# A hybrid attention and linear-attention block on 8 cores: the order tables of all five engines laid out anew

## The chip, the cores and the metric

The kernel runs on the eight cores of one Trainium2 chip, four to a die. The metric is the device time of the slowest core. Before the change the median of three runs is 686.66 us (685.78 to 690.22). A core has TensorE (PE: matmuls and transposes), VectorE (DVE), ScalarE (ACT), GpSimd (POOL) and SyncE (SP, which issues all transfers here). Each engine works through its own list of instructions in order, and the lists meet only at semaphores.

## The reference

One decoder block over 4096 rows of 1024 columns, as numpy-like code with the shapes cut away:

```
h = rms_norm(x, g_in);  proj = h @ w_in
qa, ka, va, za, qb, kb, vb, zb, a_lr, gate_a, gate_b = split(proj)
oa = sliding_window_attention(rope(qa), rope(ka), va, sinks) * silu(za);   ya = oa @ w_out_a
log_a = log_sigmoid(a_lr @ w_alpha_up + b_alpha) / 16
ob = gated_linear_attention(qb, kb, vb, log_a)          # a state carried over all earlier rows
ob = rms_norm_per_head(ob) * g_gla_norm * silu(zb);      yb = ob @ w_out_b
merged = sigmoid(gate_a) * ya + sigmoid(gate_b) * yb
out = rms_norm(x + merged @ w_o, g_final)
```

## The kernel before

**Tiling.** Each core owns 512 rows, four blocks of 128, and sees the up to 28 blocks ahead of them (blocks of zeros where there are fewer). All cores run the same program. Products of full precision are made of three float16 passes (high by high, high by low, low by high): eight k-tiles times three passes give 24 matmuls for one block by one chunk of 512 weight columns.

**First pass (to about 376 us).** For each of 32 blocks `n`, ScalarE squares the rows (`x:n`, L694), VectorE and ScalarE make the reciprocal root (`r0`, `r1`, `r2`), ScalarE writes the high half and VectorE the low half of the float16 split (both called `s:n`, L704 and L920). Own blocks and the block just ahead of them are turned by TensorE (`t`), the others by a transfer (`dt:n`). For each of 28 earlier blocks TensorE runs a chain of short steps: `k:n` projects the keys and the 16 columns of the forget gate (24 matmuls of 272 columns, L449), ScalarE copies them (`kev:n`), VectorE splits the gate columns (`ar:n`, L938 to L943), `a:n` turns them (L796), `z:n` makes the gate logits (L803), `c:n` sums the log decays (L813, L818), and `m:n` adds the block into the state (12 matmuls of 512 columns, L827). Between these stand the own blocks' projections `u:c,t` of chunk c, and `uh`, the same for the block ahead. VectorE's `silu:t,i` and `ang:i` (rotary angles, 9 or more small linked operations each; `ang:4` on ScalarE loads two tables and makes sines) and GpSimd's `rope`, `l`, `c` fill in.

**Weights.** Every chunk c of 14 is loaded in quarters (`wl:c,q`) into one staging buffer, squared by ScalarE (`wq:c,0`, `wq:c,1`, L393), summed by TensorE (`wr:c`, L402), given its scale by VectorE (`ws:c`), and split in quarters `wh:c,0..3` by three engines: ScalarE the high half (L418), VectorE the other high half and most of the low (L421, L429), GpSimd two low tiles (L438, L441). The next chunk's load waits until all of chunk c is split.

**Second pass (from 376 us).** Gates (`g:c,t` on TensorE, chunks 6 to 9), attention and linear attention of block t: `T:t` turns queries and keys, `Te:t` copies them (ScalarE high, VectorE low and the gate rows `aT`, L1677), `Z:t` (L1462) and `S:t` the logits and scores, `Zv`, `Zx`, `zsum` the decays, `Sm`, `Sx` the softmax, `fac:t` the decayed queries and keys, `GS`, `P`, `GO`, `V`, `KT`, `INC` the products. `Go:t`, `n0`, `n1`, `n2`, `n3`, `n4`, `n5`, `n6` norm and split the result of block t: `n0:t` is L1799, `n2:t` ends in L1803, `n3:t` is GpSimd's L1226. `y:j,t` are the two branch projections (chunks 10, 11), `ye:j,t` their merge (two of L1837 on VectorE), `sp:t` the split of the merged rows (L1844 to L1850), `tm:t` and `tme:t` its turn and copy (L1823), `f:j,t` the last projection (chunks 12, 13), `end:t` the final norm and store.

**Order.** Nothing decides the order at run time. Two sets of tables, `FIRST_ORDER` and `ORDER`, hold for each engine the list of its steps; five loops (`for key in FIRST_ORDER["VECTOR"]`, L880, and their like at L572, L626, L682, L758; for the second pass L1165, L1194, L1272, L1407, L1601) issue them one after the other with their waits. A step that waits holds up everything behind it on its engine. The PSUM banks that `u`, `g`, `y`, `f` and `wr` take are dealt out in TensorE's order (`Slots`).

Of the kernel before, what the change touches and what calls it, by code (L numbers as in the profile page):

```python
# [87 lines left out]
class Slots:  # L88
# [26 lines left out]
    def waits(self, s_fill, s_emp):  # L115
# [38 lines left out]
        ue:2,1 wq:3,0 c:4 zx:5 kev:6 wq:3,1 s:12 r1:13 c:5 wh:3,0 wh:3,1 wh:3,2 x:14 zx:6 wh:3,3 x:15 kev:7 s:13 kev:8
        x:16 c:6 ue:2,3 r1:14 x:17 s:14 zx:7 silu:0,1 zx:8 wq:4,0 c:7 r1:15 x:18 r1:16 kev:9 wq:4,1 ue:3,1 silu:0,3
        wh:4,0 c:8 kev:10 s:15 wh:4,1 zx:9 s:16 wh:4,2 x:19 r1:17 wh:4,3 r1:18 silu:1,1 c:9 r1:19 zx:10 kev:11 c:10
        ue:3,3 silu:1,3 zx:11 x:20 s:17 s:18 kev:12 wq:5,0 x:21 wq:5,1 s:19 zx:12 ue:4,1 c:11 x:22 kev:13 r1:20 silu:2,1
        wh:5,0 wh:5,1 c:12 zx:13 s:20 r1:21 kev:14 wh:5,2 x:23 x:24 c:13 zx:14 kev:15 silu:2,3 s:21 r1:22 r1:23 c:14
# [1 line left out]
        x:27 zx:18 kev:19 c:18 x:28 r1:26 ue:4,3 zx:19 kev:20 r1:27 s:26 c:19 x:29 r1:28 kev:21 zx:20 c:20 zx:21 s:27  # L160
        kev:22 s:28 c:21 wq:6,0 x:30 wq:6,1 r1:29 r1:30 zx:22 kev:23 s:29 s:30 zx:23 wh:6,0 c:22 x:31 kev:24 wh:6,1
        kev:25 r1:31 wh:6,2 ue:5,1 silu:3,1 c:23 zx:24 wh:6,3 s:31 zx:25 c:24 kev:26 ue:5,3 zx:26 kev:27 c:25 c:26 zx:27
        silu:3,3 c:27""",
    "VECTOR": """
# [1763 lines left out]
```

## Time and profile before

| what | before |
|---|---|
| median of 3 runs | 686.66 us |
| profiled execution | 682.32 us |
| its longest span (core 7) | 680.6 us |
| its shortest span (core 1) | 673.6 us |
| PE busy, core 7 | 568.3 us (84%), 3365 matmuls |
| DVE busy | 453.3 us (67%) |
| ACT busy | 393.6 us (58%) |
| POOL busy | 269.9 us (40%) |

The span runs from the first to the last instruction of the slowest core; 1.7 us of the execution lie outside it. A matmul that is counted as busy can be slow: the column PEclk is the granted TensorE clock as a share of full speed (1.00 is the level of 2.4 GHz, 0.50 that of 1.2 GHz; a stretch that holds both has a mean between). "Idle before" in a row of a timeline is how long the engine stood still ahead of the instruction, and the name behind the arrow is the operation that ended it.

### The profile page before, as it was taken

The page shows a single profiled execution, that of the slowest core. Times are in us where ns is not written, and L with a number is a line of the kernel's source. Part 1 is how long each engine was busy: PE and PEld are TensorE (multiplying, and loading weights), DVE is VectorE, ACT ScalarE, POOL GpSimd, SP SyncE. Part 2 cuts the span into 40 slices and gives each one's busy share as a digit, 9 for nine tenths or more (in the row PEclk, how much of TensorE's full clock was granted, in tenths as well). Part 3 has the DMA queues.
Part 4 walks back from the last instruction along what each step waited for, and adds up shares of the span by engine and source line. Part 5 has one row for each costly group of instructions (what it writes and reads, how often), then busy time and mean ns, then how long its engine had stood idle before and what let it go on. Part 6 is the DMA issues. An engine that isn't in the chain of part 4 may idle for free. (4 is left out here: it accounts for less than half of the span.)

```text
span 680.6 us, 10182 instructions; the slowest of 8 cores (673.6 to 680.6 us)
## 1 busy us (share of the span) xinstructions
PE 568.3 (84%) x3365; PEld 319.5 (47%) x3365; DVE 453.3 (67%) x1098; ACT 393.6 (58%) x953; POOL 269.9 (40%) x315
## 2 busy tenths in 40 slices
...
GB/s 221 186 97 141 107 185 32 217 63 219 30 63 185 112 137 93 132 139 159 98 32 125 0 8 118 1 124 0 1 125 2 123 32 32 124 1 212 6 32 92
DMA packets 71169, 64.77 MB, mean 95 GB/s; under 512 B 58598, under 2 KB 58700, under 8 KB 71116
## 3 DMA queue, kind: packets, MB, share of 16 engines
...
## 5 line engine op out<-in xcount | busy, mean ns | idle before, releaser
L449 PE MATMUL bank<-wbuf,hTo 128*128 128x512 f16 x1152 | 268.0, 392 | 7.8 <-POOL wbuf L441 3.4
L449 PEld LDWEIGHTS bank<-wbuf,hTo 128*128 128x128 f16 x1152 | 114.2, 101 | 148.6 <-issue 30.1
L438 POOL TENSOR_SCALAR stage<-stage,wgi 128x512 f32<-128x512 f32 x26 | 49.2, 1893 | 107.7 <-DVE wbuf L421 100.9
L449 PE MATMUL bank<-wkey,hTr 128*128 128x272 f16 x648 | 80.4, 281 | 3.9 <-DVE zs L953 3.6
L827 PE MATMUL bank<-x,kw 128*128 128x512 f16 x336 | 78.8, 385 | 2.7 <-POOL kw L675 2.7
L449 PEld LDWEIGHTS bank<-wkey,hTr 128*128 128x128 f16 x648 | 62.9, 98 | 19.9 <-issue 6.8
L429 DVE SCALAR_TENSOR_TENSOR wbuf<-stage,wgi,wbuf 128x512 f16<-128x512 f32 x72 | 66.0, 944 | 6.0 <-ACT wbuf L418 1.3
L661 POOL CAST la<-la 128x256 f16<-128x256 f32 x28 | 16.9, 603 | 121.0 <-DVE la L960 121.0
L704 ACT ACTIVATE x<-xin,rstd 128x1024 f16<-128x1024 f32 x32 | 36.6, 1145 | 26.4 <-PE bank L827 13.8
L827 PEld LDWEIGHTS bank<-x,kw 128*128 128x128 f16 x336 | 32.6, 99 | 39.9 <-POOL kw L675 4.5
L393 ACT ACTIVATE wbuf<-stage,gain_in 128x512 f16<-128x512 f32 x64 | 45.2, 712 | 5.0 <-DMA stage<-w_chunks 5.0
L418 ACT ACTIVATE wbuf<-stage,wgi 128x512 f16<-128x512 f32 x48 | 32.7, 712 | 24.8 <-DVE wgi L411 20.4
L920 DVE SCALAR_TENSOR_TENSOR x<-xin,rstd,x 128x1024 f16<-128x1024 f32 x32 | 42.4, 1327 | 4.9 <-ACT x L704 4.7
L938 DVE TENSOR_TENSOR alr<-alr,a 128x16 f32<-128x16 f32 x28 | 6.7, 238 | 47.1 <-ACT kpre L729 47.0
L694 ACT ACTIVATE junk<-xin 128x1024 f16<-128x1024 f32 x32 | 33.6, 1049 | 7.3 <-DMA xin<-x_blocks 7.0
L670 POOL TENSOR_TENSOR kw<-kpre,ek 128x256 f32<-128x256 f32 x28 | 23.7, 846 | 35.4 <-ACT ek L739 35.2
L421 DVE TENSOR_SCALAR wbuf<-stage,wgi 128x512 f16<-128x512 f32 x48 | 32.2, 671 | 2.0 <-PE bank L449 1.8
L739 ACT ACTIVATE ek<-bank 128x256 f32<-128x256 f32 x28 | 10.5, 377 | 37.6 <-PE bank L818 37.6
L441 POOL TENSOR_TENSOR wbuf<-stage,wbuf 128x512 f16<-128x512 f32 x24 | 29.5, 1228 | 2.0
L960 DVE SCALAR_TENSOR_TENSOR la<-spn,zs 128x256 f32<-128x256 f32 x28 | 13.8, 491 | 24.1 <-ACT spn L735 24.1
L449 PE MATMUL bank<-work,hTo 128*128 128x512 f16 x96 | 25.9, 436 | 3.4 <-issue 2.0
L724 ACT ACTIVATE alr<-bank,wscale 128x16 f32<-128x16 f32 x28 | 7.5, 267 | 31.1 <-PE bank L449 31.1
...
## 6 DMA issues: line engine op xcount, KB each, us to landing
...
hTr<-x SPq DMA_TRANSPOSE x27, 4.4
up<-kw SPq DMA_DIRECT2D x3, 8.5 KB
```

Source lines behind the costliest of these rows:

```text
L393: last = act.activation(dump[k], raw(c)[:, k, :], ACT.Square, scale=gains(c)[:, k:k + 1], accum_out=wsq[:, c, k:k + 1])
L418: eng.activation(w[:, 0, k, :], raw(c)[:, k, :], ACT.Copy, scale=wgi[:, c, k:k + 1]).then_inc(s_whi[0], 1)
L421: eng.tensor_scalar(w[:, 0, k, :], raw(c)[:, k, :], wgi[:, c, k:k + 1], None, ALU.mult).then_inc(s_whi[1], 1)
L429: last = dve.scalar_tensor_tensor(w[:, 1, k, :], raw(c)[:, k, :], wgi[:, c, k:k + 1], w[:, 0, k, :], ALU.mult, ALU.subtract)
L438: pool.tensor_scalar(raw(c)[:, k, :], raw(c)[:, k, :], wgi[:, c, k:k + 1], None, ALU.mult).then_inc(s_wps, 1)
L441: pool.tensor_tensor(w[:, 1, k, :], raw(c)[:, k, :], w[:, 0, k, :], ALU.subtract).then_inc(s_wlo[1], 1)
L449: last = pe.matmul(o, lhs[:, l, k0 + k, :], rhs[:, r, k0 + k, cols], start=k == n == 0, stop=k == kn - 1 and n == 2)
L670: pool.tensor_tensor(kw[:, :], kpre[n % 3][:, :], ek[n % 2][:, :], ALU.mult).then_inc(s_kw, 1)
L694: act.activation(junk[:, :], xin[n % XR][:, :], ACT.Square, accum_out=ss[:, i]).then_inc(s_xss, 1)
L704: act.activation(x16[n % X16R][:, 0, :], xin[n % XR][:, :], ACT.Copy, scale=rstd[:, i]).then_inc(s_xhi, 1)
L827: last = pe.matmul(bank[4 + 2 * p + half][:, :], kw16[n % 2][:, l, p * P:(p + 1) * P], xs[:, r, half * 512:(half + 1) * 512], start=n == i ...
L920: dve.scalar_tensor_tensor(x16[n % X16R][:, 1, :], xin[n % XR][:, :], rstd[:, i], x16[n % X16R][:, 0, :], ALU.mult, ALU.subtract).then_inc ...
```

## The change

Only the tables change: the same steps stand on the same engines in another order. Against the old tables, 19 of 95 steps of the first pass change their place relative to their neighbours on SyncE, 20 of 177 on TensorE, 127 of 249 on ScalarE, 114 of 274 on VectorE and 26 of 79 on GpSimd; in the second pass 11 of 84 on TensorE, 56 of 144 on ScalarE, 48 of 156 on VectorE, 12 of 54 on GpSimd and 2 of 32 on SyncE. Every wait stays tied to its step. The lines that the text below speaks of:

```diff
 FIRST_ORDER = {
     "SYNC": """
-        xl:0 wl:0,0 wl:0,1 wl:0,2 pos:0 wl:0,3 al:0 xl:1 xl:2 cst:0 xl:3 xl:4 xl:5 wl:1,0 wl:1,1 wl:1,2 wl:1,3 xl:6 up:0
-        xl:7 xl:8 xl:9 dt:5 wl:2,0 wl:2,1 wl:2,2 dt:6 dt:7 wl:2,3 xl:11 dt:8 xl:10 xl:12 xl:13 xl:14 dt:9 dt:10 wl:3,0
...
+        xl:0 wl:0,0 wl:0,1 wl:0,2 wl:0,3 al:0 pos:0 xl:1 xl:2 xl:3 xl:4 wl:1,0 wl:1,1 xl:5 wl:1,2 cst:0 xl:6 xl:7 wl:1,3
+        up:0 xl:8 xl:9 dt:5 wl:2,0 wl:2,1 dt:6 wl:2,2 wl:2,3 dt:7 xl:11 xl:10 xl:12 dt:8 xl:13 dt:9 xl:14 dt:10 xl:15
...
     "TENSOR": """
-        c:1 k:3 m:1 a:3 wr:2 u:1,2 z:3 c:2 k:4 u:1,3 a:4 c:3 z:4 uh:0,0 m:2 k:5 u:2,0 a:5 u:2,1 z:5 c:4 k:6 m:3 a:6 m:4
...
+        c:1 k:3 m:1 a:3 c:2 wr:2 z:3 u:1,2 k:4 u:1,3 a:4 uh:0,0 z:4 m:2 c:3 k:5 u:2,0 a:5 c:4 z:5 m:3 k:6 u:2,1 a:6 m:4
...
     "SCALAR": """
-        x:0 r1:0 wq:0,0 s:0 wq:0,1 te:0 wh:0,0 wh:0,1 x:1 wh:0,2 r1:1 wh:0,3 s:1 x:2 r1:2 ue:0,0 te:1 x:3 s:2 x:4 r1:3
...
-        zx:15 wh:5,3 s:22 x:25 ang:4 kev:16 x:26 c:15 zx:16 s:23 kev:17 r1:24 r1:25 c:16 zx:17 s:24 kev:18 c:17 s:25
...
+        x:0 r1:0 s:0 wq:0,0 wq:0,1 x:1 te:0 wh:0,0 r1:1 wh:0,1 wh:0,2 x:2 wh:0,3 s:1 x:3 r1:2 x:4 ue:0,0 te:1 r1:3 s:2
...
+        r1:23 s:22 kev:16 r1:24 s:23 c:15 zx:16 kev:17 ang:4 r1:25 c:16 zx:17 x:26 s:24 kev:18 c:17 s:25 zx:18 kev:19
...
     "VECTOR": """
-        r0:0 r2:0 s:0 ang:0 te:0 ws:0 wh:0,0 wh:0,1 r0:1 wh:0,2 r2:1 wh:0,3 s:1 r0:2 ang:1 te:1 r2:2 ang:2 r0:3 s:2 r2:3
-        ue:0,1 te:2 r0:4 ang:3 s:3 up:0 r2:4 te:3 r0:5 ang:4 s:4 r2:5 ue:0,3 te:4 ws:1 wh:1,0 wh:1,1 wh:1,2 s:5 wh:1,3
...
-        r0:9 r2:9 a:3 z:3 s:9 r0:10 l:3 wh:2,0 wh:2,1 r2:10 ar:4 r0:11 wh:2,2 a:4 r2:11 r0:12 z:4 ue:1,3 s:10 ar:5
...
-        ue:3,2 a:9 z:9 ws:4 ar:10 s:15 wh:4,0 a:10 r0:17 r0:18 r2:16 silu:1,0 wh:4,1 r0:19 r2:17 l:9 z:10 wh:4,2 r2:18
-        wh:4,3 silu:1,2 l:10 s:16 ar:11 a:11 z:11 l:11 ue:4,0 ar:12 r0:20 r2:19 a:12 s:17 s:18 r0:21 z:12 l:12 ar:13
...
+        r0:0 r2:0 s:0 ang:0 te:0 ang:1 ws:0 r0:1 wh:0,0 wh:0,1 wh:0,2 r2:1 wh:0,3 r0:2 s:1 ang:2 r0:3 te:1 r2:2 r2:3
+        ang:3 s:2 ue:0,1 te:2 r0:4 up:0 s:3 r2:4 te:3 ang:4 s:4 ue:0,3 r0:5 te:4 ws:1 r2:5 wh:1,0 wh:1,1 wh:1,2 s:5
...
+        l:2 ar:3 a:3 r0:10 r0:11 ws:2 z:3 r2:10 wh:2,0 wh:2,1 s:9 ar:4 a:4 r0:12 l:3 s:10 z:4 ue:1,3 r2:11 l:4 wh:2,2
...
+        ar:9 r2:17 silu:1,0 l:8 a:9 z:9 ue:3,2 ws:4 ar:10 s:15 l:9 wh:4,0 wh:4,1 a:10 r0:18 r0:19 silu:1,2 wh:4,2 z:10
+        s:16 l:10 ar:11 wh:4,3 a:11 z:11 l:11 r2:18 silu:2,0 s:17 ue:4,0 ar:12 a:12 z:12 s:18 ws:5 r0:20 r2:19 l:12
...
 ORDER = {
     "TENSOR": """
-        g:6,0 g:6,1 stt:0 wr:7 stp:0 T:-1 g:6,2 T:0 g:6,3 Z:0 S:0 g:7,0 g:7,1 wr:8 GS:0 P:0 GO:0 g:7,2 KT:0 V:0 T:1
...
+        g:6,0 g:6,1 stt:0 wr:7 stp:0 T:-1 T:0 g:6,2 g:6,3 Z:0 S:0 g:7,0 g:7,1 wr:8 GS:0 KT:0 P:0 GO:0 g:7,2 V:0 INC:0
...
     "SCALAR": """
-        sthi:0 wq:7,0 wq:7,1 gc:6,0 ste:0 gx:6,0 wh:7,0 wh:7,1 gs:6,0 wh:7,2 Te:-1 wh:7,3 Te:0 gx:6,1 gc:6,2 wq:8,0 Sp:0
-        Zx:0 wq:8,1 E:0 gc:7,0 Sx:0 gx:6,2 gs:6,1 wh:8,0 gs:6,2 Pe:0 Go:0 wh:8,1 gx:6,3 wh:8,2 Ke:0 gs:6,3 gx:7,0 gc:7,2
...
-        Pe:3 toe:2 wq:11,1 wh:11,0 wh:11,1 wh:11,2 wh:11,3 Go:3 n1:3 n5:3 wq:12,0 sp:0 wq:12,1 toe:3 wh:12,0 wh:12,1
...
+        wq:7,0 sthi:0 gc:6,0 wq:7,1 ste:0 gx:6,0 wh:7,0 wh:7,1 wh:7,2 wh:7,3 Te:-1 gc:6,2 Te:0 gx:6,1 Zx:0 gs:6,0 Sp:0
+        wq:8,0 E:0 gc:7,0 wq:8,1 Sx:0 gx:6,2 gs:6,1 Pe:0 wh:8,0 wh:8,1 wh:8,2 wh:8,3 Ke:0 gx:6,3 Go:0 gs:6,2 gc:7,2
...
+        wq:11,0 Pe:3 wq:11,1 toe:2 Go:3 wh:11,0 wh:11,1 n1:3 wh:11,2 wh:11,3 n5:3 wq:12,0 sp:0 wq:12,1 toe:3 wh:12,0
...
     "VECTOR": """
-        st0:0 stlo:0 init:0 ste:0 gl:6,0 gc:6,1 ws:7 wh:7,0 wh:7,1 wh:7,2 stv:0 wh:7,3 Te:-1 gl:6,1 Te:0 gc:6,3 Zv:0
-        zsum:0 Sm:0 fac:0 gc:7,1 Gm:0 gl:6,2 ws:8 wh:8,0 Pe:0 Pm:0 wh:8,1 gl:6,3 Sd:0 Ve:0 wh:8,2 gl:7,0 Iu:0 n0:0
-        wh:8,3 Te:1 gl:7,1 gc:7,3 Zv:1 zsum:1 Sm:1 gl:7,2 n2:0 fac:1 gc:8,1 Gm:1 Pe:1 n4:0 Pm:1 Sd:1 ws:9 wh:9,0 n6:0
...
-        gc:9,1 toe:0 Pe:2 Pm:2 n4:1 Gm:2 ws:10 n6:1 wh:10,0 wh:10,1 wh:10,2 wh:10,3 n0:2 Sd:2 Ve:2 gl:9,0 Te:3 gc:9,3
...
-        Sd:3 Ve:3 wh:11,0 wh:11,1 wh:11,2 wh:11,3 n0:3 ye:0,2 n2:3 n4:3 ye:1,0 n6:3 sp:0 ye:1,1 ye:1,2 ws:12 toe:3
-        wh:12,0 sp:1 tme:0 wh:12,1 wh:12,2 wh:12,3 ye:0,3 sp:2 ye:1,3 tme:1 fe:0,0 fe:0,1 tme:2 sp:3 ws:13 fe:0,2 tme:3
...
+        st0:0 init:0 stlo:0 ste:0 gc:6,1 ws:7 gl:6,0 wh:7,0 wh:7,1 wh:7,2 Te:-1 wh:7,3 stv:0 Te:0 Zv:0 zsum:0 Sm:0
+        gc:6,3 fac:0 Gm:0 gc:7,1 Sd:0 gl:6,1 ws:8 Pe:0 Pm:0 wh:8,0 gl:6,2 wh:8,1 n0:0 gl:6,3 Ve:0 Iu:0 wh:8,2 Te:1
+        wh:8,3 gl:7,0 Zv:1 gc:7,3 gl:7,1 zsum:1 Sm:1 gl:7,2 n2:0 fac:1 n4:0 Pe:1 gl:7,3 Sd:1 Pm:1 gc:8,1 Gm:1 ws:9
...
+        gc:9,1 gl:8,2 toe:0 Gm:2 n4:1 Pm:2 ws:10 Sd:2 n6:1 wh:10,0 gl:8,3 wh:10,1 wh:10,2 Ve:2 Iu:2 gl:9,0 Te:3 wh:10,3
+        gc:9,3 gl:9,1 Sm:3 Zv:3 gl:9,2 n0:2 gl:9,3 n2:2 ye:0,0 toe:1 zsum:3 n4:2 fac:3 n6:2 ye:0,1 Gm:3 Pe:3 toe:2 Pm:3
+        ws:11 Sd:3 n0:3 wh:11,0 wh:11,1 wh:11,2 Ve:3 wh:11,3 n2:3 ye:0,2 n4:3 ye:1,0 n6:3 sp:0 ye:1,1 ye:1,2 ws:12 toe:3
+        wh:12,0 wh:12,1 wh:12,2 wh:12,3 sp:1 tme:0 ye:0,3 ye:1,3 tme:1 sp:2 fe:0,0 fe:0,1 tme:2 sp:3 ws:13 fe:0,2 tme:3
...
     "SYNC": """
-        wl:11,3 xo:0 xo:1 wl:12,0 wl:12,1 wl:12,2 wl:12,3 wl:13,0 wl:13,1 wl:13,2 wl:13,3 xo:2 xo:3 end:0 end:1 end:2
+        wl:11,3 wl:12,0 wl:12,1 wl:12,2 wl:12,3 xo:0 xo:1 wl:13,0 wl:13,1 wl:13,2 wl:13,3 xo:2 xo:3 end:0 end:1 end:2
```

## Rows read from the trace of the kernel before

**Rows 1.** Spans and mean granted TensorE clock of single cores.
```profile
core 1: 673.6 us, clock 0.951
...
core 4: 679.2 us, clock 0.916
...
core 7: 680.6 us, clock 0.935
```

**Rows 2.** Busy time by stretch, core 7 (us, PE, PEld, DVE, ACT, POOL, PEclk, DMA, GB/s).
```profile
0.00:60.00 60.00, 32.19 (x228) 20.89 (x229) 40.76 (x131) 39.85 (x87) 13.22 (x33) 0.95 0.55 154
60.00:376.00 316.00, 281.86 (x1641) 158.87 (x1639) 174.01 (x447) 172.28 (x416) 143.88 (x198) 0.98 0.49 120
...
440.00:600.00 160.00, 128.17 (x803) 74.19 (x802) 142.12 (x305) 107.47 (x279) 62.99 (x43) 0.90 0.18 60
```

**Rows 3.** The same view in stretches of 5 us, core 7.
```profile
100.00:105.00 5.00, 1.66 (x8) 0.93 (x9) 4.69 (x13) 1.45 (x3) 4.46 (x4) 0.66 0.00 0
...
210.00:215.00 5.00, 4.62 (x15) 1.87 (x16) 2.05 (x3) 3.96 (x8) 3.18 (x6) 0.66 0.99 276
...
655.00:660.00 5.00, 5.00 (x21) 2.08 (x20) 2.07 (x9) 1.85 (x5) 1.27 (x1) 0.81 0.11 44
```

**Rows 4.** TensorE in order of time, 60 to 270 us (start, us, what, [idle before <-releaser]).
```profile
102.25 0.35 PE L796 MATMUL bank<-ident_b,a 128*102 128x128 bf16 x1 [2.93 <-DVE a L943]
...
104.75 4.60 PE L449 MATMUL bank<-wbuf,hT_halo 128*128 128x256 f16 x24
...
208.44 0.26 PE L796 MATMUL bank<-ident_b,a 128*102 128x128 bf16 x1 [2.25 <-DVE a L943]
...
210.38 4.45 PE L827 MATMUL bank<-x,kw 128*128 128x512 f16 x12 [1.07 <-POOL kw L675]
...
217.44 2.75 PE L827 MATMUL bank<-x,kw 128*128 128x512 f16 x12
...
265.00 0.26 PE L796 MATMUL bank<-ident_b,a 128*102 128x128 bf16 x1 [2.03 <-DVE a L943]
```

**Rows 5.** VectorE and ScalarE in order of time ahead of the idle at 102 us.
```profile
94.12 0.15 DVE L914 TENSOR_SCALAR var<-ss 128x1 f32<-128x1 f32 x1 [1.55 <-ACT junk L694]
...
92.94 1.06 ACT L694 ACTIVATE junk<-xin 128x1024 f16<-128x1024 f32 x1 [1.01 <-DMA xin<-x_blocks]
```

**Rows 6.** VectorE and ScalarE ahead of the idle at 208 and at 265 us.
```profile
202.55 2.11 DVE L429 SCALAR_TENSOR_TENSOR wbuf<-stage,wgi,wbuf 128x512 f16<-128x512 f32 x2
...
260.60 1.28 ACT L751 ACT_TABLE_LOAD   x1
```

**Rows 7.** First 60 us: VectorE in order of time, and the positions' load (last: us to landing).
```profile
13.26 1.28 DVE L920 SCALAR_TENSOR_TENSOR x<-xin,rstd,x 128x1024 f16<-128x1024 f32 x1 [3.12 <-ACT x L704]
...
pos_i<-positions SPq DMA_DIRECT2D x1, 2.5 KB, 9.5
```

**Rows 8.** TensorE and VectorE in order of time, 396 to 420 us.
```profile
410.02 0.68 PE L1462 MATMUL bank<-aT,wal 16*128 16x128 f32 x4 [2.53 <-DVE aT L1677]
...
417.25 0.42 DVE L1718 SCALAR_TENSOR_TENSOR work<-work 128x256 f32<-128x256 f32 x1 [3.80 <-ACT work L1337]
```

**Rows 9.** VectorE, GpSimd and TensorE in order of time, 575 to 600 us.
```profile
579.75 0.15 DVE L1799 TENSOR_SCALAR var<-ss 128x4 f32<-128x4 f32 x1
...
580.90 0.74 DVE L1837 SCALAR_TENSOR_TENSOR tb<-bank,ysc,sg 128x512 f32<-128x512 f32 x1
...
583.12 2.35 POOL L1226 TENSOR_TENSOR brn<-brn,proj 128x1024 f32<-128x1024 f32 x1 [3.84 <-DVE brn L1803]
...
598.73 0.57 PE L402 MATMUL bank<-wsq,gain_one 128*128 128x8 f32 x2 [6.92 <-ACT work L393]
```

**Rows 10.** VectorE and TensorE in order of time, 600 to 640 us.
```profile
620.50 1.28 DVE L1850 SCALAR_TENSOR_TENSOR o<-merged,ginv,o 128x1024 f16<-128x1024 f32 x1 [1.29 <-ACT o L1384]
...
623.45 0.68 DVE L1823 COPY hTo<-bank 128x1024 f16<-128x1024 f16 x1
...
624.23 6.46 PE L449 MATMUL bank<-work,hTo 128*128 128x512 f16 x24 [1.98 <-issue]
```

More of the change, by code:

```diff
@@ L154 @@
[L154 to L158, printed above, removed]
@@ L159 @@
-        zx:15 wh:5,3 s:22 x:25 ang:4 kev:16 x:26 c:15 zx:16 s:23 kev:17 r1:24 r1:25 c:16 zx:17 s:24 kev:18 c:17 s:25
[L160 to L163, printed above, removed]
```

80 lines of the change are left out of this document (44 added, 36 removed).

## The prediction

> **What bounds the kernel now.** I read the cores first: their spans differ by 7.0 us, and the longest is not the one with the lowest clock [rows 1]. Then core 7's busy time by stretch [rows 2]. From 60 to 376 us TensorE works 282 of 316 us while VectorE works 174: this stretch is paced by TensorE, and its 34 us of idle time are what an order can win. From 440 to 600 us VectorE works 142 of 160 us: VectorE paces it, and TensorE's gaps follow. In the first 60 us no engine is full (32 and 41 of 60). Last the order of time on TensorE. Behind some idle stretches the clock falls: 0.66 on the mean of 100 to 105 us and of 210 to 215 us [rows 3], a mixture of the 1.2 and the 2.4 GHz level. TensorE had stood 2.93, and 2.25 and 1.07 us, before that [rows 4]. The price shows in one step at both levels: twelve matmuls of `m` take 4.45 us at 210.38 and 2.75 us at 217.44 [rows 4].
>
> **Part by part.** The number of steps and their durations stay, so every term is an idle stretch or slow matmuls that another order covers. Steps are found by counting: the L796 rows are `a:n` in turn.
>
> Start. `ang:1`, nine small linked operations, now stands before `ws:0`, and ScalarE does `s:0` before `wq:0,0`. VectorE idled 3.12 us waiting for just that `s:0` [rows 7], so the angles fill a hole, and they are gone from the busy time after it. Against it: `pos` is now issued behind `wl:0,3` and `al`; it takes 9.5 us to land [rows 7], and `ang:0`, with `te:0`, `ang:1` and `ws:0` queued behind it on VectorE, waits for it. A gain as large as the hole and a loss as large bound this. I take a gain of 1.0, as the late load costs less than the hole but eats most of it. The loads `xl:3`, `xl:4` now go ahead of `cst`, and `wl:1,3` waits behind `xl:7`; no row shows ScalarE waiting for either, so nothing.
>
> `a:4` at 102.25. It waits 2.93 us for `ar:4`, which stood behind `wh:2,0` and `wh:2,1` on VectorE. These were late because `r0:10` and `l:3` stood ahead: VectorE idled 1.55 us for the squares of `x:10`, and ScalarE idled 1.01 us for its load [rows 5]. Now `xl:10` is issued before `dt:8`, `x:10` and `x:11` are squared sooner, and `l:3` comes after `ar:4`. The idle 2.93 us go. `uh` runs behind it at 4.60 us [rows 4]; scaled like `m`, by 2.75/4.45, it takes 2.84, so 1.8 more. In all 4.7. If `r0:11`, now ahead of `ws:2`, meets a late load instead, nothing is won.
>
> `a:11` at 208.44. `ar:11` stood behind `wh:4,2`, `wh:4,3`, `silu:1,2`, `l:10` and `s:16`, all full of work (the split at 202.55 is part of it [rows 6]). Now `silu:1,0` and `l:9` are done earlier, in VectorE's slack of the blocks before, and `wh:4,3` follows `ar:11`. It removes 2.25 and 1.07 us of idle and 4.45 - 2.75 = 1.7 us of slow matmuls: 5.0. What is late next: `wh:4,3` itself, first used by `u:4,1` two blocks on. Lower bound 0.
>
> `a:16` at 265.00 waits 2.03 us because `kev:16` stood behind `ang:4` and its table load of 1.28 us [rows 6] (a second follows). `ang:4` now follows `kev:17`; behind it wait `c:16` and `zx:17`, and through these `m:16` and `c:17`, which come a block later. I take 2.0; two loads that reappear there, 2.6, are the bound on the other side.
>
> Second pass, start. `Z:0` waits 2.53 us for `aT` [rows 8], with one group `g:6,3` between `T:0` and it; now two groups stand there. VectorE idled 3.80 us for `Zx:0` [rows 8], which stood behind `wq:8,0` and its load; `Zx:0` now goes first. `GS:0` followed from that chain. I take 2.5, between 0 and 3.8.
>
> From 440 to 600 us. `Te:1`, `Te:3` come before one `wh`, `Pm:0` before `wh:8,0`, `Iu:2` before `Te:3`. That closes gaps on TensorE, but VectorE's work stays, and it has only 160 - 142 = 18 us free [rows 2]. I take 2.0, from a loss of 2 to a gain of 6.
>
> `n3:3`. In [rows 9] `n0:3` runs at 579.75, behind all of `wh:11`, and `n2:3` only after the merge `ye:0,2` that ends at 581.64; GpSimd's `n3:3` starts at 583.12. From it the chain goes over `n4:3`, `n6:3`, `sp:0` and `wq:12,1` to TensorE's idle 6.92 us at 598.73. Now `Go:3` and `n0:3` precede `wh:11`, and `n2:3` precedes `ye:0,2`: 581.64 - 579.90 = 1.7 us. `Ve:3` moves behind three quarters, and `y:1,0` waits for it; what that costs falls into the 6.92 us.
>
> Tail. `f:0,1` waits 1.98 us at 624.23 for `tme:1`, which VectorE did at 623.45, behind `sp:2` and its wait for ScalarE (620.50 [rows 10]). Now `tme:1` precedes `sp:2`: 2.0. `sp:2` then ends later, but within `f:0,1`'s 6.46 us. `xo:0`, `xo:1` behind `wl:12` on SyncE delay rows needed only by `fe`: nothing.
>
> The sum is 1.0 + 4.7 + 5.0 + 2.0 + 2.5 + 2.0 + 1.7 + 2.0 = 20.9 us. I take two thirds of it, 14 us. These are core 7's gaps; core 1 is 7.0 us shorter [rows 1], has less of them to lose, and the metric is the slowest core. And a gap closed lets the next dependence show. The Trainium skill, "TensorE: Matmul & The Clock Gate", part 1, says that the ramp penalty is under 1% of a typical span, and that the number of slow matmuls varies from run to run. By it the clock's part of the sum (1.8 + 1.7 us) is all noise, and the sum would be 17.4.
>
> **The rivals.** *The first pass gives nothing.* A wait removed at 102, 208 or 265 us comes back as another, or the clock falls elsewhere. For it: gaps of 1.07 us and more are everywhere around `a` and `m` [rows 4]. Against it: each idle there has one visible cause that its table removes. Then the last four terms remain: 2.5 + 2.0 + 1.7 + 2.0 = 8.2, two thirds 5.5, and the time is 681.
>
> *A lower clock from denser work, slower.* In the tail core 7 gets 0.81 over a full stretch [rows 3], neither of the two levels, and core 4's mean over its span is 0.916 [rows 1]. If the denser first pass brought that on already there, its 282 busy us would cost 282 x (1/0.81 - 1) = 66 us for all of it. To lose my 14 us and 1% more takes 21 us, a third of the stretch, so it decides if 0.81 begins before about 275 us; from just there the time is about 694. Against it: the clock of 60 to 376 us is 0.98 now [rows 2], with TensorE 89% busy, and a few per cent more work is little. Core 4, with the lowest clock, is not the slowest. The Trainium skill (same page and part) tells of a peak-current limiter that holds a die at 13/16 once three of its cores run dense matmuls; by that rule the denser program trips it sooner, and 13/16 is the 0.81 of the row.
>
> **How the numbers follow.** The profiled execution took 682.32 us, 1.7 more than its span, and the median is 686.66, a factor of 1.0064. So 680.6 - 14 + 1.7 = 668.3, times 1.0064 = 673 us. About 1%, 6.9 us, is what a measurement of this kernel can tell from no change. Chances: the forecast 0.66 (its own range 664 to 679), nothing from the first pass 0.25, the lower clock 0.09. The range takes in the full sum with the outer bounds of the start and of VectorE's stretch (20.9 + 2.1 + 4.0 = 27.0, which gives 660) and the second case with a loss at the start (681 + 3.1 = 684): 660 to 685. Faster by over 1% 0.66, within 1% 0.25, slower 0.09.
>
> **What would show it.** In the changed trace: no idle of 2 us or more ahead of the fifth, twelfth and seventeenth L796 row, and 2.75 us for the `m` at 210 us; the second pass (first L1638) beginning some 8 us sooner than 376 us; L1462 for `Z:0` without 2.5 us of idle; L1226 for block 3 within 1.6 us of the last `wh:11` split; no idle before `f:0,1`. Mean clock of the first pass 0.99. I am wrong if the second pass begins at 374 us or later, if VectorE's stretch of 160 us grows, or if 0.81 shows before 376 us.

## The result: 643.0 us, a gain three times the forecast

The changed kernel takes **643.03 us** (median of 4 runs, 642.63 to 646.92) against 686.61 us before: ratio 0.938, interval 0.934 to 0.941. That is 43.6 us less, where 14 was forecast and 660 us was the lower end of the range. Its profiled execution took 642.70 us, so the two profiled executions differ by 39.6 us; the other 4 us lie in the kernel before, whose profiled execution (682.32 us) was a quick one. In some executions one die runs at a lower clock than the other and the time is some per cent longer: ratios and their intervals leave these out, medians are those of all executions.

The spans of the cores, and busy time by pass. Columns of the second and third view: stretch and its length, busy us of TensorE, its weight loads, VectorE, ScalarE and GpSimd (with instructions), granted TensorE clock, DMA share, GB/s. First pass and second pass of core 0, the slowest:

```profile
core 0: 641.0 us, clock 0.923
...
core 2: 626.2 us, clock 0.970
...
core 7: 639.1 us, clock 0.931
...
core 0: us, PE busy (x) PEld busy (x) DVE busy (x) ACT busy (x) POOL busy (x), PEclk, DMA share, GB/s
0.00:350.00 350.00, 307.29 (x1868) 178.46 (x1868) 221.47 (x578) 213.16 (x503) 163.22 (x231) 0.99 0.55 130
350.00:641.00 291.00, 262.37 (x1497) 141.35 (x1497) 233.69 (x520) 182.01 (x450) 111.60 (x84) 0.85 0.21 66
```

The same of core 7, the slowest, in the kernel before:

```profile
0.00:376.50 376.50, 314.23 (x1868) 179.78 (x1869) 214.76 (x578) 212.13 (x503) 157.13 (x232) 0.97 0.50 125
376.50:680.60 304.10, 254.10 (x1497) 139.77 (x1497) 238.52 (x520) 181.47 (x450) 112.75 (x84) 0.89 0.17 58
```

The first pass is 26.5 us shorter: TensorE idles 42.7 us in it instead of 62.3 and is busy 6.9 us less, because fewer of its matmuls run slow. The second is 13.1 us shorter, and its row tells a second story. TensorE idles 21 us less, but it is busy 8.3 us *more*, at a clock of 0.85 instead of 0.89. Core 2, at a mean clock of 0.970, ended 15 us before core 0.

The rows that answer to those of before, on TensorE's order of time (start us, busy us, engine, line, operation, output <- inputs, shapes, count, and idle time before it with its releaser). First `a:4` and `uh`, then the neighbourhood of `a:11`, then `a:16`:

```profile
97.47 0.22 PE L796 MATMUL bank<-ident_b,a 128*102 128x128 bf16 x1
97.53 2.78 PE L449 MATMUL bank<-wbuf,hT_halo 128*128 128x256 f16 x24
...
185.47 4.05 PE L449 MATMUL bank<-wbuf,hTo 128*128 128x512 f16 x18
192.02 1.47 PE L449 MATMUL bank<-wbuf,hTo 128*128 128x512 f16 x6 [2.50 <-DVE wbuf L429]
193.32 0.22 PE L796 MATMUL bank<-ident_b,a 128*102 128x128 bf16 x1
...
193.98 2.76 PE L827 MATMUL bank<-x,kw 128*128 128x512 f16 x12
...
244.40 0.22 PE L796 MATMUL bank<-ident_b,a 128*102 128x128 bf16 x1
```

The waits of 2.93, 2.25 and 2.03 us of [rows 4] are gone, `uh` takes 2.78 us instead of 4.60, and `m` behind `a:11` takes 2.76 instead of 4.45. But a new wait of 2.50 us stands inside `u:4,0`: it needs `wh:4,3`, the very split that was moved behind `ar:11`.

To see where the rest came from I took the same steps on TensorE in both traces and compared the time from one to the next (slowest core of each, us):

| from .. to | before | after | shorter by | forecast |
|---|---|---|---|---|
| start .. `k:1` | 61.6 | 60.4 | 1.2 | 1.0 |
| `k:1` .. `k:4` | 29.6 | 29.1 | 0.5 | no term |
| `k:4` .. `k:5` (`a:4`, `uh`) | 20.6 | 13.8 | 6.8 | 4.7 |
| `k:5` .. `k:10` | 70.4 | 64.2 | 6.2 | no term |
| `k:10` .. `k:13` (`a:11`) | 44.0 | 41.5 | 2.5 | 5.0 |
| `k:13` .. `k:16` | 31.3 | 30.0 | 1.3 | no term |
| `k:16` .. `k:18` (`a:16`) | 18.5 | 14.3 | 4.2 | 2.0 |
| `k:18` .. `g:6,0` | 100.5 | 96.8 | 3.7 | no term |
| `g:6,0` .. `g:7,3` (start of the second pass) | 64.8 | 61.3 | 3.5 | 2.5 |
| `g:7,3` .. `y:1,2` (VectorE's stretch) | 145.1 | 142.9 | 2.2 | 2.0 |
| `y:1,2` .. `y:1,3` (`n3:3`) | 22.0 | 16.4 | 5.6 | 1.7 |
| `y:1,3` .. end (tail) | 64.8 | 62.8 | 2.0 | 2.0 |

The stretches with a term of their own gave 28.0 us where the terms say 20.9. Four stretches without a term gave 11.7. No stretch grew. The sum has to be the difference of the two spans, 39.6 us, whatever caused it: that the gain of a stretch comes from the tables of that same stretch is what the experiments have to show, and for two stretches it turns out not to be so.

### The profile page after: what moved, and what is told of

The parts are those of the page before. It is cut to its first block and busy times, and to the rows that moved or that the text cites. A ratio compares the mean times of both kernels' runs of the same rounds, so it can differ in the third digit from the quotient of the medians.

```text
span 641.0 us, 10182 instructions; the slowest of 8 cores (626.2 to 641.0 us)
## 1 busy us (share of the span) xinstructions
PE 569.7 (89%) x3365; PEld 319.8 (50%) x3365; DVE 455.2 (71%) x1098; ACT 395.2 (62%) x953; POOL 274.8 (43%) x315
## 5 line engine op out<-in xcount | busy, mean ns | idle before, releaser
L449 PE MATMUL bank<-wbuf,hTo 128*128 128x512 f16 x1152 | 278.3, 403 | 10.5 <-DVE wbuf L429 3.5
L449 PEld LDWEIGHTS bank<-wbuf,hTo 128*128 128x128 f16 x1152 | 116.7, 103 | 158.9 <-issue 63.9
L438 POOL TENSOR_SCALAR stage<-stage,wgi 128x512 f32<-128x512 f32 x26 | 50.3, 1936 | 80.5 <-DVE wbuf L421 74.5
L827 PE MATMUL bank<-x,kw 128*128 128x512 f16 x336 | 77.1, 379 | 2.8 <-POOL kw L675 2.8
L429 DVE SCALAR_TENSOR_TENSOR wbuf<-stage,wgi,wbuf 128x512 f16<-128x512 f32 x72 | 64.7, 925 | 8.9 <-ACT wbuf L418 4.4
L661 POOL CAST la<-la 128x256 f16<-128x256 f32 x28 | 14.0, 500 | 75.9 <-DVE la L960 70.7
L670 POOL TENSOR_TENSOR kw<-kpre,ek 128x256 f32<-128x256 f32 x28 | 24.2, 865 | 45.8 <-ACT ek L739 45.8
L441 POOL TENSOR_TENSOR wbuf<-stage,wbuf 128x512 f16<-128x512 f32 x24 | 30.1, 1253 | 2.0
L733 ACT ACTIVATE spn<-spn 128x256 f32<-128x256 f32 x28 | 11.6, 414 | 29.2 <-DVE spn L955 29.1
L938 DVE TENSOR_TENSOR alr<-alr,a 128x16 f32<-128x16 f32 x28 | 9.5, 340 | 27.0 <-ACT kpre L729 27.0
L675 POOL TENSOR_TENSOR kw<-kw,kw 128x256 f16<-128x256 f32 x28 | 24.9, 890 | 2.2
L739 ACT ACTIVATE ek<-bank 128x256 f32<-128x256 f32 x28 | 10.6, 377 | 24.5 <-PE bank L818 24.2
```

Of the source, the lines that this page charges most:

```text
L429: last = dve.scalar_tensor_tensor(w[:, 1, k, :], raw(c)[:, k, :], wgi[:, c, k:k + 1], w[:, 0, k, :], ALU.mult, ALU.subtract)
L438: pool.tensor_scalar(raw(c)[:, k, :], raw(c)[:, k, :], wgi[:, c, k:k + 1], None, ALU.mult).then_inc(s_wps, 1)
L441: pool.tensor_tensor(w[:, 1, k, :], raw(c)[:, k, :], w[:, 0, k, :], ALU.subtract).then_inc(s_wlo[1], 1)
L449: last = pe.matmul(o, lhs[:, l, k0 + k, :], rhs[:, r, k0 + k, cols], start=k == n == 0, stop=k == kn - 1 and n == 2)
L675: pool.tensor_tensor(kw16[n % 2][:, 1, :], kw[:, :], kw16[n % 2][:, 0, :], ALU.subtract).then_inc(s_kw, 1)
L827: last = pe.matmul(bank[4 + 2 * p + half][:, :], kw16[n % 2][:, l, p * P:(p + 1) * P], xs[:, r, half * 512:(half + 1) * 512], start=n == i ...
```

## The experiments

Two theories were put against each other. **SUM**: a wait that is closed stays closed to the end, all the small ones included, and nothing is to be taken off. **DISCOUNT**, the prediction's: only the named waits count, and a third comes back. A third question came with the traces: what the lower clock does. Most kernels are mixtures of the two sets of tables: the order of before up to a step of TensorE, the new order from there up to a second step, then what is left in the order of before. Their tables are wrapped otherwise, so that line numbers of e1 to e8 are one or two higher. The kernel before ran at 685.7 to 687.4 us beside them.

**e1_first, e2_second: one pass new, the other as before.**

```diff
 FIRST_ORDER = {            # e1_first: all five tables new
 ORDER = {                  # e2_second: all five tables new
```

> The tables of the first pass new, those of the second pass as before. Theory SUM (a wait that is closed stays closed, on every core, and nothing is to be taken off): the first pass of the changed kernel was 24.9 us shorter on core 0 and 20.4 us on core 1, so about 24 us: 662.5 us. Theory DISCOUNT (the prediction's: the next dependence takes a third back, and only the waits named in it count, 1.0 + 4.7 + 5.0 + 2.0 = 12.7): 8.5 us, 678 us. If the lower clock (0.81) answers to the denser first pass alone, TensorE shows it before 450 us here on at least three cores of a die.

> The tables of the second pass new, those of the first pass as before. SUM: what is left of 43.6 after the first pass, 19 us: 667 us; on cores whose clock stays above 0.95 in the second pass it is 24 us shorter than before, on cores at 0.81 about 13. DISCOUNT (the prediction's 8.2 of named waits, two thirds): 5.5 us, 681 us. If the lower clock needs both passes dense, no core shows 0.81 over 20 us before 560 us and the gain is 24 us: 662 us.

Measured: 657.6 us (ratio 0.957, interval 0.955 to 0.959) with the first pass new, and 667.5 us (median; the profiled execution took 662.8) with the second. DISCOUNT with its 678 and 681 is out. The first pass gives even more than SUM's 24: 28.8 us. A reason that fits is in the cores. With old tables the first pass ended between 368.9 and 376.2 us on the eight cores of the kernel before, and as late as 378.7 on those of e2_second; with new ones it ended between 345.3 and 349.6 us in e1_first. The time is that of the slowest core, and the new tables draw the cores together. In e2_second the second pass of all eight cores took 273 to 275 us (to the last matmul) against 297 to 301 before, with mean clocks over the whole span of 0.952 to 0.968, so some 23 us; that is what the new tables of the second pass give where the clock holds. The gains of the two, 28.8 and 24 (its two shortest executions took 661.9 and 662.8 us), make 53 us, 9 more than the changed kernel's 43.6. The clock fits that: no core of these two profiles shows 0.81 (mean clock from 450 to 580 us: 0.86 to 0.92), while six cores of the changed kernel were at 0.81 from 480 to 500 us, and its other two, cores 2 and 3, ended at 626.2 and 631.4 us.

**e3_a4: the new order only between `a:3` and `u:2,0`.**

```diff
 TENSOR
-wr:2 u:1,2 z:3 c:2 k:4 u:1,3 a:4 c:3 z:4 uh:0,0 m:2
+c:2 wr:2 z:3 u:1,2 k:4 u:1,3 a:4 uh:0,0 z:4 m:2 c:3
 VECTOR
...
-r0:10 l:3 wh:2,0 wh:2,1 r2:10 ar:4
+ws:2 z:3 r2:10 wh:2,0 wh:2,1 s:9 ar:4 a:4 r0:12 l:3
```

> Kernel before, with the new order of all engines only between a:3 and u:2,0 (where a:4 waited 2.93 us and uh ran slow). SUM: TensorE's start of k:5 comes 6.8 us sooner after k:4 as in the changed kernel, and the whole 6.8 us are still there at the end: 679.8 us. DISCOUNT: 4.7 x 2/3 = 3.1 us, 683.5 us. Rival NOTHING (the wait comes back at the next a steps): 686.6 us, with TensorE late again by a:6 or k:8.

Measured: 682.1 us (0.992, interval 0.989 to 0.995), 4.3 us less in the medians. The interval, 3.4 to 7.6 us, still holds SUM's 6.8 and just leaves out DISCOUNT's 3.1. The profile says why it is less than 6.8:

```profile
89.68 0.61 PE L819 MATMUL bank<-la,triN 128*128 128x256 f16 x2 [2.64 <-POOL la L664]
...
104.75 0.22 PE L797 MATMUL bank<-ident_b,a 128*102 128x128 bf16 x1
104.80 2.78 PE L450 MATMUL bank<-wbuf,hT_halo 128*128 128x256 f16 x24
```

`a:4` no longer waits and `uh` is fast. But `c:2`, which the new order does before `u:1,2`, now waits 2.64 us for GpSimd's `l:2`: in the changed kernel the steps ahead of the seam have been reordered too, so that `l:2` is ready. From `k:1` to `k:4` the eight cores take 33.1 to 37.1 us here against 29.6 before, and from `k:4` to `k:5` 13.8 as in the changed kernel. A piece cut out of a new order has a price at its seam. So I asked the opposite:

**e7_undo_a4: the changed kernel with the old order put back between the same two steps.**

```diff
 TENSOR
-c:2 wr:2 z:3 u:1,2 k:4 u:1,3 a:4 uh:0,0 z:4 m:2 c:3
+wr:2 u:1,2 z:3 c:2 k:4 u:1,3 a:4 c:3 z:4 uh:0,0 m:2
```

> The changed kernel, with the order of before put back between a:3 and u:2,0 on all engines. SUM: the wait of a:4 comes back with the slow uh, 6.8 us: 649.8 us. From the run that made this change alone to the kernel before (4.3 us): 647.3 us. If the new tables behind it have slack that takes such a delay up: 643 us.

Measured: 649.0 us, 5.9 more than the changed kernel's 643.0; 649.8 was SUM's number. The two ran on different occasions, and the changed kernel run again later (e13_after, below) took 637.9 us, so that the closeness to 649.8 is in part luck. What holds is in the trace. `k:6` begins at 121.6 instead of 114.8 us and the second pass at 356.9 instead of 350.1: 6.8 us at both, 235 us apart. Nothing between the two takes the delay up. The rows of `a:4`, `z:4` and `uh`:

```profile
98.57 0.26 PE L798 MATMUL bank<-ident_b,a 128*102 128x128 bf16 x1 [0.31 <-DVE a L945]
...
100.86 0.28 PE L805 MATMUL bank<-up,aTp 102*128 102x256 bf16 x1 [1.60 <-DVE aTp L950]
101.07 4.45 PE L451 MATMUL bank<-wbuf,hT_halo 128*128 128x256 f16 x24
```

Idle time of 1.9 us in all, and the 24 matmuls behind it cost 4.45 instead of 2.78 us. Core 2 of before idled 1.25 and 1.63 us at the same two places and ran them in 2.78:

```profile
98.87 0.26 PE L796 MATMUL bank<-ident_b,a 128*102 128x128 bf16 x1 [1.25 <-DVE a L943]
...
101.19 0.28 PE L803 MATMUL bank<-up,aTp 102*128 102x256 bf16 x1 [1.63 <-DVE aTp L948]
101.40 2.78 PE L449 MATMUL bank<-wbuf,hT_halo 128*128 128x256 f16 x24
```

What decides is not the length of the idle time alone, and the runs don't settle it.

**e4_small: the new order only between `u:2,0` and `k:10`**, where the prediction had no term.

```diff
 TENSOR
-u:2,1 z:5 c:4 k:6 m:3 a:6 m:4 z:6 c:5 wr:3 k:7
+c:4 z:5 m:3 k:6 u:2,1 a:6 m:4 z:6 wr:3 c:5 k:7
...
```

> Kernel before, with the new order only between u:2,0 and k:10, a stretch for which the prediction had no term: its waits are of 0.3 to 2.1 us (a:6, k:8, k:6, k:7). SUM: 6.4 us less, 680.2 us. If only the waits that the prediction named count: 0, 686.6 us.

Measured: 679.6 us (0.989, interval 0.985 to 0.992), 6.8 us less. Tables for which I had no term are worth as much as the largest one I had. But most of it did not come from the waits of 0.3 to 2.1 us in that stretch: on the slowest core `k:10` stood only 1.5 us ahead, `k:12` 7.5 and `k:13` 5.6 us. With VectorE's work done earlier `a:11` waited 0.1 instead of 2.3 us, and the `m` behind it was not slow:

```profile
202.60 0.26 PE L797 MATMUL bank<-ident_b,a 128*102 128x128 bf16 x1
...
204.53 2.76 PE L828 MATMUL bank<-x,kw 128*128 128x512 f16 x12 [1.07 <-POOL kw L676]
```

From `k:10` to `k:13` it took 39.9 us instead of 44.0. The wait of `a:11`, which I had put down to the tables around it, was closed by those of the blocks ahead.

**e5_a11: the new order only between `a:9` and `k:13`.**

```diff
 VECTOR
-silu:0,2 l:8 r2:15 ue:3,2 a:9 z:9
+r0:17 silu:0,2 r2:15 r2:16 r2:17 silu:1,0 l:8 a:9 z:9
...
```

> Kernel before, with the new order only between a:9 and k:13, around a:11. SUM: in the changed kernel the lead of TensorE grew from 13.9 to 17.1 us over this stretch, since u:4,0 waited 2.5 us for the split wh:4,3 that was moved behind ar:11: 3.2 us, 683.2 us. If the prediction's 5.0 were there in full and its statement held that wh:4,3 is not needed before u:4,1: 681.4 us and no wait in front of or inside u:4,0. DISCOUNT: 3.3 us. NOTHING: 686.4 us.

Measured: 689.0 us, slower than before (1.004, interval 1.001 to 1.007), which none of the theories had. On the slowest core:

```profile
187.56 0.39 PE L804 MATMUL bank<-up,aTp 102*128 102x256 bf16 x1 [5.80 <-DVE aTp L949]
187.75 4.25 PE L828 MATMUL bank<-x,kw 128*128 128x512 f16 x12
```

`silu:1,0` and three `r2` steps stand ahead of `a:9` here, and `z:9` waits 5.80 us for it. In the changed kernel, whose blocks ahead are reordered too, `z:9` has no such wait. From `k:10` to `k:13` the stretch itself took 41.5 us, as in the changed kernel. So the term was good for 2.5 us, not 5.0, and not by these tables alone: together they cost time, and e4_small closed the wait without them.

**e6_ang4: one step moved on one engine.**

```diff
 SCALAR
-s:22 x:25 ang:4 kev:16 x:26 c:15 zx:16 s:23 kev:17 r1:24
+s:22 x:25 kev:16 x:26 c:15 zx:16 s:23 kev:17 ang:4 r1:24
```

> Kernel before, with one step moved on one engine: ang:4 behind kev:17 on ScalarE. SUM: a:16 loses its wait of 2.03 us, and c:15 and k:17 behind it (1.4 and 3.9 us before, 0.6 and 2.9 after) run fast: 2.0 to 3.8 us, 683 to 684.5 us. Rival: the two table loads come back in front of m:16 or c:17, 0 us, 686.4 us.

Measured: 683.0 us (0.997, interval 0.994 to 0.999), 2.7 us less. The slowest core of its profile:

```profile
263.02 0.22 PE L797 MATMUL bank<-ident_b,a 128*102 128x128 bf16 x1
...
264.45 2.94 PE L450 MATMUL bank<-wkey,hTr 128*128 128x272 f16 x24 [0.17 <-DVE zs L954]
268.06 2.76 PE L828 MATMUL bank<-x,kw 128*128 128x512 f16 x12 [0.67 <-POOL kw L676]
```

`a:16` begins 2.0 us sooner than in [rows 4], and `k:17`, at 2.94 us, is not slow (on core 7 of before it took 3.9). 0.67 us come back in front of `m:15`. The lead is 2.4 us at the start of the second pass. A step moved without a seam gave about what its row says (the interval is 0.5 to 4.0 us).

**e8_mid, e9_tail, e12_begin2: the second pass in three parts.**

```diff
 TENSOR                                        # e12_begin2: up to V:0
-g:6,2 T:0 g:6,3 Z:0 S:0 g:7,0 g:7,1 wr:8 GS:0 P:0 GO:0 g:7,2 KT:0
+T:0 g:6,2 g:6,3 Z:0 S:0 g:7,0 g:7,1 wr:8 GS:0 KT:0 P:0 GO:0 g:7,2
 VECTOR                                        # e8_mid: from T:1 to y:1,2
-ws:11 Sd:3 Ve:3 wh:11,0 wh:11,1 wh:11,2 wh:11,3 n0:3 ye:0,2 n2:3
+ws:11 Sd:3 n0:3 wh:11,0 wh:11,1 wh:11,2 Ve:3 wh:11,3 n2:3 ye:0,2
 VECTOR                                        # e9_tail: behind y:1,2
-sp:1 tme:0 wh:12,1 wh:12,2 wh:12,3 ye:0,3 sp:2 ye:1,3 tme:1
+wh:12,1 wh:12,2 wh:12,3 sp:1 tme:0 ye:0,3 ye:1,3 tme:1 sp:2
...
```

> Kernel before, with the new order only in the second pass from T:1 (439 us) to y:1,2. The prediction: VectorE paces this stretch, it has 18 of 160 us free, so 2 us: 684.4 us. SUM: from g:7,3 to y:1,2 the changed kernel's core 2, whose clock was 0.97, gained 9.8 us on core 1 of before: 677 us, with VectorE busy over 90% of the stretch.

> Kernel before, with the new order only behind the start of y:1,2 in the second pass: on VectorE the rest of wh:12 goes ahead of sp:1, tme:1 goes ahead of sp:2; ScalarE and GpSimd change places to match. The prediction's term for the tail is 2.0 us, and a closed wait has so far stayed closed: 684 us. SUM over a core with an undisturbed clock (f:0,1 waits 4.2 us on core 1 of before, f:1,0 2.1 us): up to 6 us, 680 us.

> Kernel before, with the new order only from the start of the second pass to V:0 (T:0 one group sooner, Zx:0 ahead of wq:8,0, KT:0 ahead of P:0). The prediction's term is 2.5 us; the changed kernel's lead grew from 26.4 us at g:6,0 to 30.0 us at g:7,3 on the cores shown, 3.6 us: 682.8 us.

Measured: e8_mid 677.7 us (0.986, interval 0.979 to 0.993, so 5 to 14 us less), e9_tail 679.3 (0.989, 0.987 to 0.992), e12_begin2 685.3 (0.999, 0.995 to 1.002: no difference that can be told, and SUM's 682.8 lies outside). e8_mid holds the reorder of `n3:3` too, which its expectation left out; the prediction's terms for it are 3.7 us, not 2. By stretches, on cores that were not at the lower clock: from `g:7,3` to `y:1,2` 136.7 us against 148.4, from there to `y:1,3` 17.3 against 22.1; the tail of e9_tail 53.8 against 61.8; the start of e12_begin2 61.3 against 64.5, of which the old middle gives 1.5 back (149.9).

VectorE does pace the middle. The same stretch, `g:7,3` to `y:1,2`, on core 1 of before and on core 2 of the changed kernel:

```profile
433.80:582.20 148.40, 120.48 (x759) 69.57 (x758) 129.88 (x280) 98.77 (x259) 58.27 (x40) 0.90 0.18 64
```

```profile
406.70:545.30 138.60, 117.74 (x761) 68.79 (x759) 131.48 (x291) 100.78 (x263) 62.44 (x44) 0.91 0.18 63
```

VectorE was busy 88% of it and is busy 95% now: its room shrank from 18.5 to 7.1 us, where I let the order win 2 us of the 18 that [rows 2] show.

The tail, `y:1,3` to the last matmul, depends on the clock. Core 7 of before, then core 0 and core 2 of the changed kernel:

```profile
608.40:673.20 64.80, 60.90 (x267) 26.65 (x265) 40.76 (x83) 22.11 (x48) 22.56 (x15) 0.81 0.24 81
```

```profile
570.80:633.60 62.80, 60.70 (x267) 26.72 (x265) 37.93 (x83) 23.84 (x50) 20.30 (x15) 0.81 0.27 83
...
562.60:618.80 56.20, 51.82 (x267) 24.73 (x265) 38.78 (x84) 23.44 (x50) 21.39 (x15) 0.97 0.23 85
```

At 0.81 TensorE is busy 61 us either way and the order wins just the 2.0 us of idle that [rows 10] show. A core at a higher clock has more idle time there: core 1 of before waited 4.23 us before `f:0,1` and 2.1 us in `f:1,0`, and it is such cores that gain 5.6 to 8.

**e10_start: the new order only up to `u:1,0`.**

```diff
 VECTOR
-ws:0 wh:0,0 wh:0,1 r0:1 wh:0,2 r2:1 wh:0,3 s:1 r0:2 ang:1 te:1
+ang:1 ws:0 r0:1 wh:0,0 wh:0,1 wh:0,2 r2:1 wh:0,3 r0:2 s:1 ang:2 r0:3 te:1
...
```

> Kernel before, with the new order only up to u:1,0 (the first 48 us: SyncE's loads, ang:1 ahead of ws:0, s:0 ahead of wq:0,0). The prediction's term is 1.0 us, between -3.1 and +3.1. SUM: t:0 begins 2.7 us sooner, k:0 only 1.0 us: 685.4 us. Rival: the late pos and cst loads cost more than the hole, above 687 us.

Measured: 683.9 us (0.996, interval 0.993 to 0.999): some 2.7 us. The profile's cores reach `k:1` at 58.1 to 60.6 us, before at 58.8 to 61.6, so about 1 us of it is seen there; the rest lies within the interval, 0.5 to 4.9 us.

**e11_wh43: the wait inside `u:4,0` closed, and e13 to e15 beside each other.** On VectorE:

```diff
-z:10 s:16 l:10 ar:11 wh:4,3 a:11
+z:10 wh:4,3 s:16 l:10 ar:11 a:11
```

> The changed kernel with one step moved on one engine: wh:4,3 from behind ar:11 to before s:16 on VectorE. Its wait of 2.50 us inside u:4,0 should go, ar:11 should end about 2 us later (191 us) than it did, which u:4,0 covers until 190.9. SUM: 2.0 to 2.3 us off the first pass, 641 us. Rival: later r2:18 and the transpose dt:16, now 3 us later, come back as a wait of k:16 or k:17: 643 us. Rival CLOCK: the first pass is shorter, but more cores fall to 0.81 in the second pass: 643 us or more.

Measured: 639.2 us in the median of seven executions, of which three took 630.2 to 630.9 us (ratio 0.922, interval 0.917 to 0.928). It looked like a gain of over ten from a wait of two. In the profile the wait in `u:4,0` is gone, and one of 1.49 us stands in front of `m:9`:

```profile
191.18 0.22 PE L796 MATMUL bank<-ident_b,a 128*102 128x128 bf16 x1
...
193.49 2.76 PE L827 MATMUL bank<-x,kw 128*128 128x512 f16 x12 [1.49 <-POOL kw L675]
```

From `k:10` to `k:13` it takes 39.5 us instead of 41.5. The rest is clock: all eight cores have a mean of 0.963 to 0.975, and their second pass took 273 to 274 us, against 283.5 on core 0 of the changed kernel and 273.4 on its core 2, at 0.970. So the changed kernel itself ran again, with this one and a third that also puts `c:9` ahead of `silu:1,3` on GpSimd.

```diff
-l:10 silu:1,3 c:9 c:10         # e15_wh43_c9 only, beside the move of wh:4,3
+l:10 c:9 silu:1,3 c:10
```

> The changed kernel itself once more, beside the two kernels below. Theory SHARED CLOCK: the 0.81 that four to six cores had in its second pass in every one of its first three runs (slowest span 641 us, while core 2 took 626.2 us at 0.97) is nothing that its tables bring on, but a state of the chip that comes and goes: some runs now end at 631 to 633 us with all cores above 0.96. Theory DENSITY: the 0.81 belongs to this program: 643 us again, no run under 638 us, while the kernel with wh:4,3 moved is under 632.

> The changed kernel with wh:4,3 ahead of s:16, once more. Undisturbed its first pass is 1.9 us shorter than the changed kernel's. SHARED CLOCK: 1 to 2 us below the undisturbed runs of the changed kernel beside it, about 631 us. DENSITY: 631 us in nearly all runs, 10 us below the changed kernel.

> As the kernel above, and on GpSimd c:9 ahead of silu:1,3. With wh:4,3 moved, m:9 waited 1.49 us for c:9, which ran behind silu:1,3 (2.5 us). SUM: that wait goes, 1.5 us below the kernel above, 629.5 us. Rival: silu:1,3, now later, delays c:10 and m:10: equal to the kernel above.

Measured: 637.9, 638.4 and 639.7 us, ratios 0.931, 0.930 and 0.931, each within 0.003. The three can't be told apart. The changed kernel itself is 5 us below its 643.0 of the first time, with the kernel before at 685.7 and 686.6 us. Neither theory had its numbers: no execution at 631 to 633 with all clocks above 0.96, executions of the changed kernel under 638 (634.9 the shortest), and no gap between the kernels. e11_wh43 and these three also ran on different chips (numbers 9 and 0), so what differs between them may be the time or the chip. Two executions of one and the same program, e11_wh43 (core 2) and e14_wh43_again (core 4), in the stretches 350 to 450, 450 to 560 and 560 to 620 us:

```profile
350.00:450.00 100.00, 91.23 (x610) 54.36 (x609) 81.43 (x194) 75.17 (x189) 34.46 (x28) 0.95 0.14 48
450.00:560.00 110.00, 89.69 (x588) 52.05 (x587) 102.87 (x221) 78.00 (x203) 48.93 (x33) 0.93 0.20 68
560.00:620.00 60.00, 56.52 (x292) 26.71 (x290) 44.36 (x90) 25.30 (x52) 26.12 (x18) 0.95 0.23 80
```

```profile
350.00:450.00 100.00, 91.40 (x609) 54.22 (x608) 81.66 (x182) 76.07 (x188) 36.83 (x26) 0.95 0.14 43
450.00:560.00 110.00, 99.12 (x579) 55.60 (x577) 101.36 (x224) 75.75 (x199) 46.69 (x33) 0.79 0.21 68
560.00:620.00 60.00, 57.78 (x256) 25.78 (x257) 39.92 (x75) 22.04 (x44) 23.67 (x16) 0.81 0.20 62
```

Alike up to 450 us; then one stays at 0.93 and the other falls to 0.79, and is busy 9 us more in 110. Second pass: 273 us here, 283.5 there. The first passes of e13, e14 and e15 ended at 345.0 to 348.9, 342.7 to 345.2 and 343.2 to 346.2 us, so with the split moved the last core ends its first pass 2.7 to 3.7 us sooner (2 of it between `k:10` and `k:13`). The medians don't show it, with executions of one kernel spread over 6 us. e15's wait did not go away either: 1.59 us now stand in front of `m:10` for the same GpSimd step of the next block, and `k:10` to `k:13` takes 39.7 us. A version that is surely faster than the changed kernel was not found.

## Why the prediction was wrong, point by point

- **The direction and its cause** were right: idle stretches of TensorE and the slow matmuls behind them, closed by the order alone.
- **Where 30 us went.** 673 us was forecast and 643 measured. 11.7 us of that are stretches without a term, 7.1 are terms that were too small (28.0 where they say 20.9), 6.9 are the third that was taken off, and 4 come from the last step: the factor 1.0064 from a profiled execution to the median was carried over, and in the changed kernel it is 643.03/642.70 = 1.0005.
- **The gaps without a term** are the step that failed most. The sum holds only waits of 2 us and more and what hangs on them, and no reason was given for putting the rest at nothing. On core 7, from `k:1` to the second pass, TensorE idled 33.5 us, of which 9.3 lie in waits of 2 us and more; on core 0 of the changed kernel 15.1 are left. e1_first shows it with no core at 0.81: 28.8 us less from a pass whose terms say 12.7 before anything is taken off.
- **"I take two thirds of it"** failed too. It cost 7 of the 20.9 us, and its first reason was a misreading of [rows 1]. Core 1 was 7.0 us shorter, so I said it had less to lose. It had less in the first pass (369.3 us to core 7's 376.5), but the metric is the slowest core. Core 2 of before idled 1.25 us ahead of `a:4` and ran `uh` in 2.78 us, core 7 idled 2.93 and took 4.60. From `k:4` to `k:5` the old tables took 17.1 to 24.2 us over the cores of nine profiles, the new ones 13.8 us on all 48 cores of six. Which core pays how much changes from one execution to the next: the slowest core of before paid 20.6 of at most 20.7 us, that of e6_ang4 17.6 of at most 23.3. Its second reason, a gap closed lets the next one show, came true twice (`u:4,0`, and `m:9` in e11_wh43) and in each case at a place that could be named; as a flat rate it was wrong (e1_first, e6_ang4, and the first pass of e7_undo_a4). Gains did come back in e5_a11, whose tables cost time alone, and in e12_begin2, where 1.5 of 3.2 us returned in the old middle.
- **`a:4`**: right in place, 6.8 instead of 4.7: `z:4`'s idle of 1.1 us and the slow `c:3` belonged to it.
- **`a:11`**: 2.5 instead of 5.0. "First used by `u:4,1` two blocks on" was false. `u:4,0` multiplies with all four quarters of chunk 4, and waited 2.50 us for the last. The forecast waits went, 5.0 us, and this one came, 2.5. That the tables around `a:11` would close them was wrong too: e5_a11, with these alone, lost time, and e4_small closed `a:11`'s wait with the blocks ahead.
- **`a:16`**: 2.0 forecast; 2.3 between `k:16` and `k:18` in e6_ang4 alone, 4.2 with its neighbours. No table load came back in the path.
- **Start**: 1.0, measured 1.2. **Start of the second pass**: 2.5, measured 3.5 in the stretch, and no difference that can be told when it stands alone (e12_begin2); `Z:0` still waits 1.1 us.
- **VectorE's stretch**: that it paces was right, the size wrong, 2.0 (at most 6) for what is 10 us between the two cores shown, at 0.90 and 0.91. 18 us of room were in the row, and no reason was given why an order should win only a ninth of them. On the slowest core only 2.2 us of it were left, because the clock took the rest.
- **`n3:3`**: 1.7, measured 5.6. `Go:3`, `n0:3` and `n2:3` took the whole chain to `wq:12,1` along, and of the idle 6.92 us of [rows 9] 1.4 are left, one step later.
- **Tail**: 2.0, measured 2.0 on a core at 0.81 and 5.6 on one at 0.97.
- **The rival of a lower clock** came half true. 0.81 did not begin before 376 us and so did not decide. But core 0 has it through the whole tail and much of 450 to 560 us, and core 2 of the same execution, which never has it, shows what it costs: a second pass of 273.4 us against 283.5 on core 0. The Trainium skill, "TensorE: Matmul & The Clock Gate", part 1, has a peak-current limiter that takes a die to 13/16 once three of its cores run dense matmuls. The level agrees (0.81). That the whole die goes there does not: cores 0 and 1 of the changed kernel are at 0.81 from 480 to 500 us, while cores 2 and 3, of the same die, have 0.91 and 0.97 and no 0.81 row. That it is reached by density alone the runs do not bear out either: one program had it in the profiled execution of e14_wh43_again and not in that of e11_wh43, which ran at another time and on another chip.
- **The ramp penalty.** The same page of the Trainium skill puts it at under 1% of a typical span. Here it is more. TensorE is busy 314.2 us in the first pass of core 7 before, at a clock of 0.97, and 302.5 to 302.8 us on six cores of e14_wh43_again, at 1.00, with the same matmuls: 11.5 us, 1.7% of the span. Counting the slow matmuls as noise would have made the forecast worse.
- **The sign posts**: no idle of 2 us before the fifth, twelfth and seventeenth L796 row, `m` at 2.76, clock 0.99 in the first pass, L1226 for block 3 at 545.91 us, 1.5 us behind the last `wh:11` split, no idle before `f:0,1`: as said. The second pass began 26.4 us sooner, not 8.
